# Split activations stored as rows of 8-token pieces in reverse order, read from high addresses to low

## What was changed

`x_hi`, `x_lo`, `x_split` and `x_split_o` all hold a row per tile and part. Inside a row the pieces of 8 tokens stand in reverse: the last tokens at the lowest addresses, and within a piece the 8 tokens in rising order. The writers (ScalarE, VectorE) write through the same reversed view, and the matmuls read tokens in their order, so that the pieces come from high addresses to low. The matmuls, their order, their columns and their results' places are the same. The low part that took two VectorE instructions a tile in one stage takes one now, and the functions that say when a tile's memory is free follow the new layout.

```diff
--- before.py
+++ after.py
@@ -74,9 +74,7 @@
 XG = P // NX
 XP = P // XG
 NT = N3 - NX
-PIECE = 16
-ROWS = 12
-TILES = 3
+PIECE = 8
 PAIRS = XP + P
 VSLOT = 3
 X_FIRST, X_LAST, V_FIRST, V_LAST = 1, 24, 27, 119
@@ -248,36 +246,35 @@
     HG = place("h_rows", [P, KT, P], F32, r1 + 8 * GJ * NT)
     (OUT, ACC), e13 = lay(r2, [("out_sums", [P, KT, N3], F32), ("v_sums", [P, D], F32)])
     assert e13 <= dd
-    (XSO, VG1, VG2), e13 = lay(xh_at, [("x_split_o", [P, (2 * KT + TILES - 1) // TILES, 2, ROWS, TILES, PIECE], F32R),
-                                       ("v_row1", [P, D], F32), ("v_row2", [P, D], F32)])
+    (XSO, VG1, VG2), e13 = lay(xh_at, [("x_split_o", [P, 2 * KT, NT], F32R), ("v_row1", [P, D], F32), ("v_row2", [P, D], F32)])
     assert e13 <= raw_at
 
-    groups = (2 * KT + TILES - 1) // TILES
-    XS = place("x_split", [P, groups, 2, T // (2 * PIECE), TILES, PIECE], F32R, xh_at)
-    assert 4 * groups * T * TILES <= raw_at - xh_at
-
-    def piece_tile(x, kk, lo, n):
-        t = 2 * kk + lo
-        return x[:, t // TILES, :, 0:n // (2 * PIECE), t % TILES, :].rearrange("p i j e -> p j i e")
+    XS = place("x_split", [P, 2 * KT, T], F32R, xh_at)
+    assert 4 * 2 * KT * T <= raw_at - xh_at
+
+    def in_pieces(a):
+        return a.rearrange("p (q e) -> p q e", e=PIECE)
+
+    def from_end(row):
+
+        return in_pieces(row)[:, ::-1, :]
 
     def x_s(kk, lo, n=T):
-        return piece_tile(XS, kk, lo, n)
+        return from_end(XS[:, 2 * kk + lo, :])[:, 0:n // PIECE, :]
 
     def x_o(kk, lo):
-        return piece_tile(XSO, kk, lo, NT)
-
-    def in_pieces(a):
-        return a.rearrange("p (j i e) -> p j i e", i=2, e=PIECE)
+        return from_end(XSO[:, 2 * kk + lo, :])
+
+    def x_a(x, kt, c0=0, n=L):
+        return from_end(x[:, kt, :])[:, c0 // PIECE:(c0 + n) // PIECE, :]
 
     def row_free(kk):
-        end = 4 * T * TILES * ((2 * kk + 1) // TILES + 1)
-        return (end - 1) // (4 * L) + 1
+        return (4 * T * (2 * kk + 2) - 1) // (4 * L) + 1
 
     N_EARLY = sum(row_free(k) < KT for k in range(KT))
 
     def tile_free(kk):
-        end = 4 * 2 * ROWS * PIECE * TILES * ((2 * kk + 1) // TILES + 1)
-        return (TILES * ((end - 1) // (4 * T * TILES)) + TILES - 1) // 2 + 1
+        return (4 * NT * (2 * kk + 2) - 1) // (4 * T) // 2 + 1
 
     (ZG1,), e14 = lay(dd + 2 * row, [("z_group1", [P, GJ, NT], F32)])
     assert e14 <= dd + 8 * row
@@ -878,7 +875,7 @@
                 return pe.matmul(dst, wlo, xhi, start=False, stop=stop)
 
             def rows_of(kt, c0, n):
-                return XH[:, kt, c0:c0 + n], XL[:, kt, c0:c0 + n]
+                return x_a(XH, kt, c0, n), x_a(XL, kt, c0, n)
 
             def pieces_of(kt, c0, n):
                 return x_s(kt, 0, n), x_s(kt, 1, n)
@@ -918,12 +915,12 @@
             for kt in range(KT):
                 pe.wait_ge(x_lo, kt + 1)
                 for bank, c0 in ((A[2], 0), (A[3], HALF)):
-                    m = mm3(bank[0:32, 0:HALF], wgh[:, kt, :], wgl[:, kt, :], XH[:, kt, c0:c0 + HALF], XL[:, kt, c0:c0 + HALF],
+                    m = mm3(bank[0:32, 0:HALF], wgh[:, kt, :], wgl[:, kt, :], x_a(XH, kt, c0, HALF), x_a(XL, kt, c0, HALF),
                             kt == 0, kt == KT - 1)
                 if kt == KT - 1:
                     m.then_inc(g_rdy, 1)
                 wcol = slice(kt * P, kt * P + P)
-                m = mm3(bk[0][:, :], WH[0][:, wcol], WL[0][:, wcol], XH[:, kt, NM:L], XL[:, kt, NM:L], kt == 0, kt == KT - 1)
+                m = mm3(bk[0][:, :], WH[0][:, wcol], WL[0][:, wcol], *rows_of(kt, NM, T), kt == 0, kt == KT - 1)
             m.then_inc(w_used, 1)
 
             def c_columns():
@@ -1232,7 +1229,7 @@
             act.activation(rb1[:, HALF:L], A[1][:, 0:HALF], ACT.Sqrt, bias=col[:, EPSC, 0:1], scale=1.0 / D).then_inc(rt_rdy, 1)
             for kt in range(KT):
                 act.wait_ge(u_rdy, kt + 1)
-                act.activation(XH[:, kt, :], R1[:, kt, :], ACT.Copy).then_inc(x_hi, 1)
+                act.activation(x_a(XH, kt), in_pieces(R1[:, kt, :]), ACT.Copy).then_inc(x_hi, 1)
                 if kt == 8:
                     hi(16, 1, 1)
 
@@ -1688,9 +1685,9 @@
                                          ).then_inc(u_rdy, 1)
                 if kt >= 1:
                     dve.wait_ge(x_hi, kt)
-                    dve.tensor_tensor(XL[:, kt - 1, :], R1[:, kt - 1, :], XH[:, kt - 1, :].bitcast(F32), ALU.subtract).then_inc(x_lo, 1)
+                    dve.tensor_tensor(x_a(XL, kt - 1), in_pieces(R1[:, kt - 1, :]), x_a(XH, kt - 1).bitcast(F32), ALU.subtract).then_inc(x_lo, 1)
             dve.wait_ge(x_hi, KT)
-            dve.tensor_tensor(XL[:, KT - 1, :], R1[:, KT - 1, :], XH[:, KT - 1, :].bitcast(F32), ALU.subtract).then_inc(x_lo, 1)
+            dve.tensor_tensor(x_a(XL, KT - 1), in_pieces(R1[:, KT - 1, :]), x_a(XH, KT - 1).bitcast(F32), ALU.subtract).then_inc(x_lo, 1)
             lo(1, 1)
             dve.tensor_scalar(nbias[:, :], bias[:, 0:NB_A1], -1.0, None, ALU.mult).then_inc(nb_rdy, 1)
 
@@ -1914,10 +1911,8 @@
                     if scale is None:
                         dve.tensor_tensor(x_s(k, 1), in_pieces(src(k)), h, ALU.subtract).then_inc(x_lo, 1)
                     else:
-                        for i in range(2):
-                            o = dve.scalar_tensor_tensor(x_s(k, 1)[:, :, i, :], in_pieces(src(k))[:, :, i, :], col[:, scale, k:k + 1],
-                                                         h[:, :, i, :], ALU.mult, ALU.subtract)
-                        o.then_inc(x_lo, 1)
+                        dve.scalar_tensor_tensor(x_s(k, 1), in_pieces(src(k)), col[:, scale, k:k + 1], h, ALU.mult, ALU.subtract
+                                                 ).then_inc(x_lo, 1)
 
             def r2tile(k):
                 return R2[:, k, :] if isinstance(k, int) else R2[:, ds(k, 1), :].rearrange("p o t -> p (o t)")
```

## The computation

```python
u = rmsnorm(h, norm1_w)
proj = u @ w_in + b_in            # q, k, v, o, gates, glu, branch gates
y_a = mlstm_branch(...)           # 8 heads, both directions
y_b = conv_branch(...)            # GLU, 31-tap depthwise convolution, layernorm, silu, @ w_conv_out
h = h + (sigmoid(g_a) * y_a + sigmoid(g_b) * y_b) @ w_o
h = h + peer(rmsnorm(h, norm2_w)) # query u @ w_q, top 16 of 128 x 128 experts per head,
                                  # z = expert_u . u, out = sum gates * gelu(z) * expert_v
out = rmsnorm(h, final_norm_w)[:, N_META:]
```

## Baseline

| | |
|---|---|
| median of 3 runs | 4276.99 us (4272.01 to 4285.82) |
| profiled execution, span | 4281.2 us |
| TensorE matmul busy | 4220.8 us, 99%, 24994 matmuls |
| TensorE weight load busy | 3891.0 us, 91% (overlaps the matmuls) |
| split matmuls from `x_hi`, `x_lo` | 3 x 896 of 512 columns, 3 x 1792 of 264; idle before them 1.2 us |
| split matmuls from `x_split` | 3 x 1024 of 512 columns, 3 x 2048 of 352; idle before them 15.2 us |
| split matmuls from `x_split_o` | 3 x 2048 of 352 columns; idle before them 0.8 us |
| VectorE busy | 3370.4 us, 79% |
| ScalarE busy | 1387.6 us, 32% |
| GpSimd busy | 953.6 us, 22% |
| granted TensorE clock | 9 tenths or more of full speed in each of 40 slices |
| DMA | 1326.29 MB, mean 310 GB/s |

### One profiled run, no edit

How to read it: one execution, slowest core, us unless ns; L and a number is a source line. 1 busy time by engine, 2 the same in 40 slices (tenths; PEclk the granted TensorE clock), 3 DMA queues, 4 the chain that set the end, 5 groups by cost and what they waited for, 6 DMA issues and landing times. The chain is left out here.

```text
span 4281.2 us, 66086 instructions
## 1 busy us (share of the span) xinstructions
PE 4220.8 (99%) x24994; PEld 3891.0 (91%) x24994; DVE 3370.4 (79%) x3918; ACT 1387.6 (32%) x1596; POOL 953.6 (22%) x848
## 2 busy tenths in 40 slices
PE   7999999999999999999999999999999999999998
PEld 6888888989989888888789999999999999999998
DVE  5776766888888845555898988977786989999996
ACT  4222222222222233123223666623333323333332
POOL 1212221100100020011121333344441222222223
PEclk9999999999999999999999999999999999999999
DMA  6888897798888996989844998999997989999995
GB/s 225 304 296 304 294 312 254 254 286 288 288 286 291 308 329 219 310 288 340 291 163 151 346 351 347 366 384 376 376 366 278 353 331 371 371 382 379 372 366 196
DMA packets 395180, 1326.29 MB, mean 310 GB/s; under 512 B 29472, under 2 KB 202528, under 8 KB 279360
## 3 DMA queue, kind: packets, MB, share of 16 engines
q1 hardware_dynamic: 298352, 892.67, 60.2%
q0 software_dynamic: 62224, 391.99, 23.3%
q10 hardware_dynamic: 34496, 40.37, 2.7%
HBM read 1130.49 MB, written 328.53 MB: 341 GB/s over the span
## 5 line engine op out<-in xcount | busy, mean ns | idle before, releaser
L1215 ACT ACTIVATE w_hi<-w_raw 128x2048 fp32r<-128x2048 f32 x432 | 826.2, 1913 | 1582.8 <-PE bank L878 1408.8
L1658 DVE TENSOR_TENSOR w_lo<-w_raw,w_hi 128x2048 fp32r<-128x2048 f32 x432 | 997.6, 2309 | 247.8 <-ACT w_hi L1215 244.7
L876 PE MATMUL bank<-x_split,w_hi 128*128 128x352 f32 (+1 forms) x3072 | 1063.1, 346 | 15.2 <-DVE w_lo L1658 14.6
L877 PE MATMUL bank<-x_split,w_hi 128*128 128x352 f32 (+1 forms) x3072 | 1060.9, 345 | 0.0
L878 PE MATMUL bank<-x_split,w_lo 128*128 128x352 f32 (+1 forms) x3072 | 1056.5, 344 | 0.0
L876 PE MATMUL bank<-x_hi,w_hi 128*128 128x264 f32 (+1 forms) x2688 | 863.8, 321 | 1.2 <-DVE kT L1707 1.2
L877 PE MATMUL bank<-x_lo,w_hi 128*128 128x264 f32 (+1 forms) x2688 | 862.8, 321 | 0.0
L878 PE MATMUL bank<-x_hi,w_lo 128*128 128x264 f32 (+1 forms) x2688 | 862.6, 321 | 0.0
L877 PE MATMUL bank<-x_split_o,w_hi 128*128 128x352 f32 x2048 | 657.0, 321 | 0.0
L876 PE MATMUL bank<-x_split_o,w_hi 128*128 128x352 f32 x2048 | 655.2, 320 | 0.8 <-DVE z_group L2089 0.8
L878 PE MATMUL bank<-x_split_o,w_lo 128*128 128x352 f32 x2048 | 654.5, 320 | 0.0
(11 more groups left out here) (333 smaller groups left out, 4186.9 us busy)
## 6 DMA issues: line engine op xcount, KB each, us to landing
v_rows<-v_blocks SPq DMA_DIRECT2D x128, 1024.0 KB, 10.5
w_raw<-u_blocks SPq DMA_DIRECT2D x128, 1024.0 KB
w_raw<-v_blocks SPq DMA_DIRECT2D x128, 1024.0 KB
w_raw<-w_proj SPq DMA_DIRECT2D x112, 1024.0 KB
u_raw_a<-u_blocks SPq DMA_DIRECT2D x99, 1024.0 KB, 8.4
u_rows<-u_turned_a SPq DMA_DIRECT2D x396, 256.0 KB, 5.6
g_scratch<-g_chunk SPq DMA_DIRECT2D x11, 2048.0 KB, 11.2
z_scratch<-z_stage POOLq DMA_DIRECT2D x112, 176.0 KB
```

What stands on the lines that cost most here:

```text
L876: pe.matmul(dst, whi, xhi, start=start, stop=False)
L877: pe.matmul(dst, whi, xlo, start=False, stop=False)
L1215: act.activation(WH[s][:, :], RAW[s][:, :], ACT.Copy).then_inc(w_hi, 1)
L1658: dve.tensor_tensor(WL[s][:, :], RAW[s][:, :], WH[s][:, :].bitcast(F32), ALU.subtract).then_inc(w_lo, 1)
```

## Measured

Slower: a run takes 1.0% more time than it did.

The kernel with the change took 4321.68 us (median of 4 runs, 4320.19 to 4326.91) against 4279.44 us before: ratio 1.0105, 95% interval 1.0091 to 1.0119. It is 1% slower; 4235 us, 1% faster, had been forecast.

What follows compares the result with a forecast made beforehand. TensorE was taken to bound the kernel, by matmul count times distance between starts. Savings of 19 us in the first stage and 23 us behind it, together 42 us, gave 4235 us, 8 in 10 between 4130 and 4360.

Steps and rivals of the forecast that it cites:

- TensorE's rate bounds the kernel: Whole kernel: TensorE is busy 99% of the span, so time is matmul count times distance between starts.
- the loss above one column a cycle is a clash with other engines: Stages behind the first: a downward walk clashing less with other reads and writes saves 1.5 ns a matmul, 23 us.
- the first stage would gain what pieces gave elsewhere, 19 us: First stage: pieces save 3 ns on 2688 512-column and about 2 ns on 5376 264-column matmuls, 19 us.
- The way to the other side: All 23,400 matmuls: 8-token pieces with jumps make reads 4 ns dearer, 94 us, 4370 us; slower by over 0.3%: 0.33.

## Review

### Why the prediction was wrong

**Main cause.** The time is the number of matmuls times the distance between their starts, and the new order of addresses makes that distance longer: 228.3 to 232.9 ns with 512 columns, 157.6 to 159.7 with 352 columns from `x_split`, 158.0 to 162.0 from `x_split_o`, with TensorE busy throughout and its granted clock full in the stretches where this was read. The last stage alone, 6144 matmuls at 4.0 ns more, is 24.6 of the 39.9 us between the two profiled spans. It is TensorE's own reading of its operands that sets it: a kernel with only these matmuls, all other engines still, gave 233.0 ns for reversed pieces of 8 and 228.7 for alternated pieces of 16, and the same with VectorE, ScalarE and loads at 388 GB/s running.

**That TensorE's rate bounds the kernel** was right. It is busy 99% of the span in both kernels, and the growth is in the stages where the distances grew.

**That the loss above one column a cycle is a clash with other engines** was the step that failed, and with it the direction: 4321.7 us lies inside the range given, but the kernel became slower. The forecast took 1.5 ns off each of 15,360 matmuls (23 us) because a downward walk would meet the upward accesses of the rest less. No run shows such a clash: in the kernel of matmuls alone, switching the other engines on changed no layout by more than about 1 ns. In the layer these matmuls moved 2.1 to 4.6 ns further apart instead. The Trainium skill, page "SBUF — State Buffer", section "SBUF: two separate sides", says that PE, which is TensorE, never waits on any other engine's accesses to this memory; the still and the busy stretch, 233.0 ns in both, agree with it.

**That the first stage would gain what pieces gave elsewhere, 19 us,** failed too. The forecast compared the first stage's plain rows, 232 ns, with the 16-token pieces behind it, 229 ns, and put the 3 ns down to the pieces. But the rows of the two stages also differ in length and start. In the kernels of matmuls alone, plain rows that start 16 tokens into a row of 528, as in the first stage, stood 231.9 ns apart, and plain rows of 512 tokens 226.6 to 227.7. So with 512 columns the old pieces, at 228.7 ns, gave nothing; they cost 1 to 2 ns. Only with 352 columns did they save some 2 ns (157.6 against 159.7 in the layer). In the first stage the reversed pieces moved the 512-column matmuls from 231.8 to 233.9 ns and left those of 264 columns at 121.8, and the stage grew by 4.4 us. Nor does alternation as such pay: with pieces of 8 tokens in place of 16 the whole kernel took 4596.7 us, ratio 1.0746, at 250.4 ns for 512 columns.

**The way to the other side** named in the forecast, dearer reads, is what happened. It set 4 ns on each of 23,400 matmuls, 94 us; the last stage alone bears that size out, and the whole grew by 42 us. Its reason was wrong. Short pieces with a jump after each are not what costs: 16-token reversed pieces, with half the jumps, took 4338.7 us, more than the 4321.7 us with 8, and reversed pieces of 16, 8, 4 and 1 token all lay at 233 ns with nothing else running.

**The parts of the change.** With the rows kept plain and nothing reversed the kernel took 4298.5 us, ratio 1.0046 (1.0029 to 1.0063) to the kernel before. So giving up the old alternation costs about 20 us (with an interval of 12 to 27), all of it in the 352-column forms (157.6 to 159.7 ns and 158.0 to 159.8), since plain rows of 512 columns are even faster (226.6 ns). The reversal adds about as much again, at 512 columns (226.6 to 232.9) and in the last stage (159.8 to 162.0), where rows stand at a pitch of 352 tokens; for 352 columns at a pitch of 512 it costs nothing (159.7 in both). The reversal is the only edit between that kernel and the changed one, which stands at ratio 1.0105.

**What the sum of distances leaves over.** Over the whole of the stages on `x_split`, leaving out pauses, the mean distance went from 228.9 to 233.3 ns (3072 matmuls) and from 157.9 to 160.0 (6144), which makes 26 us; the stages grew by 10.8. Pauses took up the difference: the time by which single distances exceed the usual one by more than 25 ns came to 44.5 us before and 29.0 us after, 15.5 less. TensorE's idle time fell from 20.6 to 13.2 us, as slower matmuls waited less for the low parts of the weights, and its time at 1.2 GHz, which came next to these idle times, fell from 23.9 to 6.8 us. The forecast counted neither. That the slower matmuls are why the idle times and the slow spells became fewer is an inference from the two traces; no run changed it alone.

**What stays open** is why an order has the price it has. Plain rows of 512 columns lose their advantage (226.6 to 233 ns) when the weights start 16 columns further on, and most of it (231 ns) when only 32 columns of weights are loaded, so the reads of the two operands matter together there; but neither changes reversed rows, at 233. No run separated this further.

### What to carry to other kernels

When TensorE is the bound and its matmuls stand 7 to 9% further apart than a column a cycle, the address order of the moving operand is worth measuring by itself: a kernel of nothing but the matmuls, 96 for each layout, gave the layer's distances within about 1 ns in under 1.2 ms of chip time. Measure each width, pitch and start apart, since the best order for 512 columns (plain at a pitch of 2048 bytes) was not the best for 352 (alternated pieces of 16), and don't carry a gain from one to the other. Make sure that the granted clock is full: at 0.85 all layouts but one stood 250 to 251 ns apart. And compare the sum of distances with the growth of each stage, since here some 15 us of 26 went into pauses that became shorter.

### What the runs showed of the hardware that was not expected

- The same 512 columns, with the same weight loads, stood from 227 to 251 ns apart by the order of their addresses alone. No order reached 213 ns. The Trainium skill, page "TensorE: Matmul & The Clock Gate", section "Wait — 56ns, not 53.3ns?", gives 215.7 ns for 512 columns from start to start; the fastest here was 226.6 ns in float32r, so the measured number stands.
- Reversed pieces of 1, 4, 8 and 16 tokens cost the same, 233 ns with nothing else running.
- Plain rows of 512 columns stood 226.6 ns apart at one start of the weights and 233 ns at a start 16 columns later.
- Alternated pieces of 16 tokens are among the fastest orders, alternated pieces of 8 the slowest: 228.3 against 250.4 ns in the layer, at 512 columns.
- In the kernel of matmuls alone, on one core, TensorE was granted 0.85 of full speed, between the two levels of 1.2 and 2.4 GHz, with unscaled values in every row of the moving operand, and 1.00 with the moving operand at zero. The two ran once each and on different chips, so that the values are the cause is not shown. At 0.85 plain, reversed and 16-token alternated rows all stood 250 to 251 ns apart.
